# The last layer norm of a MoE layer: product with the gain on VectorE, expert gathers issued first

### What is the reference?

```python
x = layer_norm(ALPHA * x + moe(x, w_router, b_router, wg, wu, wd), ln2_g, ln2_b)

def layer_norm(x, g, b):
    mu = jnp.mean(xf, axis=-1, keepdims=True)
    var = jnp.mean(jnp.square(xf - mu), axis=-1, keepdims=True)
    return ((xf - mu) * lax.rsqrt(var + LN_EPS) * g + b).astype(x.dtype)
```

### Which lines change?

GpSimd issues all eighteen gathers before anything else. It keeps the two operations of one column, and gives up the product with `g2`. VectorE takes that product, and does it and the addition of `b2` one tile behind the statistics.

```diff
         @block.gpsimd
         def _(pool):
-            for t in range(AHEAD):
-                gather(t)
-            step(G.memset(half[:], -0.5))
-            for t in range(NT + 1):
-                if t + AHEAD < NT:
-                    gather(t + AHEAD)
-                if t < NT:
-                    n = tokens(t)
-                    pool.wait_ge(S("ln2_stats"), t + 1)
-                    step(G.tensor_tensor(st[0:n, t, 14:15], st[0:n, t, 13:14], half[0:n], ALU.pow))
-                    G.tensor_scalar(st[0:n, t, 15:16], ..., -1.0, ALU.mult, ALU.mult).then_inc(S("ln2_scale"), 1)
-                if t >= 1:
-                    x = xr[0:tokens(t - 1), t - 1, :]
-                    pool.wait_ge(S("y_normed"), t)
-                    G.tensor_tensor(x, x, g2[0:tokens(t - 1)], ALU.mult).then_inc(S("y_gained"), 1)
+            for t in range(NT):
+                n = tokens(t)
+                for k in range(2):
+                    pool.indirect_dma_start(out=r[k][0:n, t, :], ..., in_=eo_d, ...).then_inc(S(f"r_loaded{t}_{k}"), 16)
+            nc.gpsimd.memset(half[:], -0.5).then_inc(S("half_set"), 1)
+            pool.wait_ge(S("half_set"), 1)
+            for t in range(NT):
+                n = tokens(t)
+                pool.wait_ge(S("ln2_stats"), t + 1)
+                nc.gpsimd.tensor_tensor(st[0:n, t, 14:15], ..., half[0:n], ALU.pow).then_inc(S("ln2_rstd"), 1)
+                pool.wait_ge(S("ln2_rstd"), t + 1)
+                nc.gpsimd.tensor_scalar(st[0:n, t, 15:16], ..., -1.0, ALU.mult, ALU.mult).then_inc(S("ln2_scale"), 1)
 ...
         @block.vector
-            for t in range(NT + LAG):
+            for t in range(NT + 1):
                 if t < NT:
 ...
-                if t >= LAG:
-                    x = xr[0:tokens(t - LAG), t - LAG, :]
-                    dve.wait_ge(S("y_gained"), t - LAG + 1)
-                    V.tensor_tensor(x, x, b2[0:tokens(t - LAG)], ALU.add).then_inc(S("y_ready"), 1)
+                if t >= 1:
+                    n = tokens(t - 1)
+                    x = xr[0:n, t - 1, :]
+                    dve.wait_ge(S("y_normed"), t)
+                    step(V.tensor_tensor(x, x, g2[0:n], ALU.mult))
+                    V.tensor_tensor(x, x, b2[0:n], ALU.add).then_inc(S("y_ready"), 1)
```

More of the change, by code:

```diff
@@ L1801, in combine @@
     S = semaphores(nc, ctx)
-    AHEAD = 3
-    LAG = 3
     with ctx:
@@ L1837, in gather @@
                                                 S(f"r_loaded{t}_{k}"), 16)
-            for t in range(AHEAD):
-                gather(t)
-            step(G.memset(half[:], -0.5))
-            for t in range(NT + 1):
-                if t + AHEAD < NT:
-                    gather(t + AHEAD)
-                if t < NT:
-                    n = tokens(t)
-                    pool.wait_ge(S("ln2_stats"), t + 1)
-                    step(G.tensor_tensor(st[0:n, t, 14:15], st[0:n, t, 13:14], half[0:n], ALU.pow))
-                    G.tensor_scalar(st[0:n, t, 15:16], st[0:n, t, 12:13], st[0:n, t, 14:15], -1.0, ALU.mult, ALU.mult).then_inc(S("ln2_scale"), 1)
-                if t >= 1:
-                    x = xr[0:tokens(t - 1), t - 1, :]
-                    pool.wait_ge(S("y_normed"), t)
-                    G.tensor_tensor(x, x, g2[0:tokens(t - 1)], ALU.mult).then_inc(S("y_gained"), 1)
+            nc.gpsimd.memset(half[:], -0.5).then_inc(S("half_set"), 1)
[3 more added lines that the diff above has]
+                pool.wait_ge(S("ln2_stats"), t + 1)
+                nc.gpsimd.tensor_tensor(st[0:n, t, 14:15], st[0:n, t, 13:14], half[0:n], ALU.pow).then_inc(S("ln2_rstd"), 1)
+                pool.wait_ge(S("ln2_rstd"), t + 1)
+                nc.gpsimd.tensor_scalar(st[0:n, t, 15:16], st[0:n, t, 12:13], st[0:n, t, 14:15], -1.0, ALU.mult, ALU.mult).then_inc(S("ln2_scale"), 1)
         @block.scalar
```

### What did one profiled run look like?

One profiled execution on the slowest core, in us unless ns is written; L12 is line 12 of the kernel. 1 busy time (PEld: TensorE's weight loads), 2 busy tenths in 40 slices (PEclk: granted clock), 3 DMA queues, 4 the chain that ended last, 5 costly groups with the idle time before them and its releaser, 6 DMA issues. The chain is left out here.

```text
span 1520.2 us, 16147 instructions
## 1 busy us (share of the span) xinstructions
PE 1318.4 (87%) x5597; PEld 813.6 (54%) x5597; DVE 775.7 (51%) x1787; ACT 398.4 (26%) x805; POOL 431.7 (28%) x460
## 2 busy tenths in 40 slices
PE   5898899999999999999898997996289999999800
PEld 2566565755656656656654544653156666666500
DVE  0024125778778878988897988333300000000078
ACT  1142424324324224224314212311011111111111
POOL 5103024052151251261055012002231111113487
PEclk9999899999999898999898988575679999999955
DMA  8966645536543443443333333001078766667163
GB/s 272 313 200 210 231 145 179 173 108 201 155 159 123 146 147 112 146 147 108 113 113 122 110 94 118 1 14 29 4 252 301 235 218 234 211 203 250 35 221 121
DMA packets 146265, 238.60 MB, mean 157 GB/s; under 512 B 17211, under 2 KB 117474, under 8 KB 146194
## 3 DMA queue, kind: packets, MB, share of 16 engines
q1 hardware_dynamic: 131298, 197.66, 40.3%
q0 software_dynamic: 10064, 29.16, 5.9%
q10 hardware_dynamic: 4832, 10.88, 2.3%
HBM read 211.38 MB, written 26.29 MB: 156 GB/s over the span
## 5 line engine op out<-in xcount | busy, mean ns | idle before, releaser
L1188 PE MATMUL bank_pair<-win,xT 128*128 128x384 f32 (+7 forms) x1152 | 450.6, 542 | 14.8 <-DMA win<-in_w_in 13.7
L1188 PEld LDWEIGHTS bank_pair<-win,xT 128*128 128x128 f32 (+1 forms) x1152 | 213.3, 193 | 192.0 <-issue 100.9
L897 DVE MAX8 top<-score 128x8 f32<-128x384 f32 (+6 forms) x201 | 174.9, 870 | 4.0
L898 DVE MATCH_REPLACE8 score<-top,score 128x384 f32<-128x384 f32 (+6 forms) x201 | 171.9, 855 | 0.0
L1282 PE MATMUL bank_pair<-w_out,yT 128*128 128x512 f32 (+1 forms) x288 | 131.2, 610 | 0.4 <-ACT yT L623 0.4
L1641 DVE COPY rows<-bank_pair 32x1024 f32<-32x1024 f32 x16 | 19.4, 1212 | 170.3 <-PE bank_pair L1677 170.3
L567 POOL TENSOR_TENSOR small<-small,pexp 128x4 f32<-128x4 f32 (+1 forms) x9 | 9.4, 1049 | 335.9 <-DVE small L1078 335.9
L1677 PE MATMUL bank_pair<-wd,hT 128*128 128x512 f32 (+1 forms) x192 | 98.8, 653 | 0.0
L1551 POOL DMA_INDIRECT xg<-x_rows,ids x32 | 30.1, 941 | 229.1 <-PE bank_pair L1656 215.9
L1282 PEld LDWEIGHTS bank_pair<-w_out,yT 128*128 128x128 f32 (+1 forms) x288 | 52.8, 186 | 74.0 <-issue 72.2
L1142 PE MATMUL bank_pair<-ident,lm 128*128 128x128 f32 (+2 forms) x234 | 43.2, 312 | 45.8 <-ACT lm L733 15.8
(11 more groups left out here) (339 smaller groups left out, 2091.7 us busy)
## 6 DMA issues: line engine op xcount, KB each, us to landing
win<-in_w_in SPq DMA_DIRECT2D x90, 768.0 KB, 4.4
win<-in_w_in SPq DMA_DIRECT2D x18, 1024.0 KB, 5.3
win<-in_w_in SPq DMA_DIRECT2D x18, 840.0 KB, 5.2
win<-in_w_in SPq DMA_DIRECT2D x18, 800.0 KB, 4.6
wg<-in_w_exp_gate SPq DMA_DIRECT2D x12, 1024.0 KB, 6.2
wu<-in_w_exp_up SPq DMA_DIRECT2D x12, 1024.0 KB, 9.4
wd<-in_w_exp_down SPq DMA_DIRECT2D x12, 1024.0 KB, 11.1
expert_rows<-rows ACTq DMA_DIRECT2D x16, 512.0 KB, 3.3
```

Source lines behind the costliest of these rows:

```text
L897: step(V.max(top8[0:n], sc))
L898: step(V.match_replace(sc, top8[0:n], sc, NEG))
L1188: last = mmul(zb[0:n, 0:w], xT[:, kk, 0:n], win[:, i % NWIN, k, 0:w], start=(kk == 0), stop=(kk == KD - 1))
```

### What were the times without the change?

| | before |
|---|---|
| median of three runs | 1520.9 us |
| the three runs | 1512.1, 1520.9, 1523.42 us |
| span of the profiled execution | 1520.2 us |
| `combine`, first gather to the end of the span | 1446.16 to 1520.2 us |
| VectorE busy, 1470 to 1480 us | 9.86 of 10 us |
| GpSimd busy, 1470 to 1480 us | 9.41 of 10 us |
| ScalarE busy, 1470 to 1480 us | 2.44 of 10 us |

### Did it help?

Slower: a run takes 0.55% more time than it did.

| | before | changed |
|---|---|---|
| median of 20 runs each | 1516.9 us | 1525.24 us |
| ratio, changed to before | | 1.0055 (95% interval 1.0031 to 1.008) |
| span of the profiled execution | 1520.2 us | 1517.4 us |
| first gather issued at | 1446.16 us | 1434.86 us |
| `combine`: first gather to the end of the span | 74.04 us | 82.54 us |

What follows compares the result with a forecast made beforehand. The prediction took the chain of waits in the last 74 us to run almost wholly through VectorE. Its terms summed as 13 + 1 - 5 = 9 us slower, for a forecast of 1530 us, with a range of 1520 to 1539 us.

Steps and rivals of the forecast that it cites:

- The main cause: At the first normalized tile: VectorE wants it at 1460.0 us, gets it at about 1473 us, and stands still about 13 us.
- The cycle: VectorE's time per tile in `combine`: loses about 2.1 us of waiting, gains a 1.22 us product, falls to about 6.7 us.
- The size of the gain: Over the last 74 us: with the shorter cycle and nothing else changed, VectorE would be done some 5 us earlier.
- The tail: At the last tile: power operation, bias and ScalarE pass outlast the one product and addition covering them, about 1 us more.
- The way to the other side: In `combine`: gathers issue much faster with nothing between, the stall shrinks to a few us, the shorter cycle wins, about 1516 us.

### Why was the prediction right, and where two of its terms were off?

The forecast was 9 us slower, and the medians of twenty runs lie 8.3 us apart; the stage itself grew by 8.50 us. The forecast time was 1530 us and the measured median 1525.24 us. Most of that gap is the starting point: the forecast added its 9 us to a median of three runs, 1520.9 us, and the median of twenty is 1516.9 us.

**The main cause.** The first power operation of GpSimd stood behind all eighteen gathers, while VectorE, in the changed order, wanted the first normalized tile right after the second tile's statistics. VectorE stood still for 12.64 us. The forecast put this at 13 us, from 0.98 + 0.30 us a gather and a little more for those that VectorE's work slows. That it is the cause is shown by undoing it: with the gathers spread as before and the product left on VectorE, the wait was 0 and the stage took 70.03 us, against 82.54 us changed and 74.04 us before. With fourteen gathers ahead instead of eighteen the wait was 7.70 us and the stage 77.46 us. It takes both halves: with the gathers still first, but product and addition three tiles behind the statistics, the wait was 3.9 us and the stage 72.59 us.

**The cycle.** The forecast said that VectorE's time for a tile in the middle of the stage would fall from 7.49 to about 6.7 us; it fell to 6.67 us. The pair of weighted additions went from 4.68 to 2.60 us, since GpSimd's product no longer held it up, and the product on VectorE cost 1.21 to 1.23 us. The Trainium skill, "SBUF — State Buffer", section "Who interferes with whom", says that a VectorE instruction with two SBUF inputs contends with a GpSimd instruction that reads SBUF, and one with a single input does not (outside the two-port modes). The trace agrees on both: the weighted additions and GpSimd's product took turns, while the statistics beside that product kept their 0.69 and 0.68 us in the run with the gathers first and the product on GpSimd.

**The size of the gain, mis-sized.** The forecast gave the shorter cycle "some 5 us" over the stage. From the second weighted addition on, and without the waits for normalized tiles, VectorE took 1517.12 - 1452.80 - 2.47 = 61.85 us before and 1514.42 - 1441.50 - 12.64 - 1.43 = 58.85 us after, so the gain was 3.0 us. What was held up in the kernel before is in its timeline, pairs of weighted additions at L1881 and additions of `b2` at L1889. Shown is each held row, but of the three pairs of 4.68 us only one:

```profile
1464.29 3.84 DVE L1881 SCALAR_TENSOR_TENSOR xr<-r,w_at,xr 128x1024 f32<-128x1024 f32 x2
...
1485.90 4.68 DVE L1881 SCALAR_TENSOR_TENSOR xr<-r,w_at,xr 128x1024 f32<-128x1024 f32 x2
...
1492.25 3.41 DVE L1889 TENSOR_TENSOR xr<-xr,b 128x1024 f32<-128x1024 f32 x1
...
1495.58 4.79 DVE L1881 SCALAR_TENSOR_TENSOR xr<-r,w_at,xr 128x1024 f32<-128x1024 f32 x2
...
1507.39 2.77 DVE L1889 TENSOR_TENSOR xr<-xr,b 128x1024 f32<-128x1024 f32 x2
...
1512.64 4.48 DVE L1889 TENSOR_TENSOR xr<-xr,b 128x1024 f32<-128x1024 f32 x2 [2.47 <-POOL xr L1855]
```

Against 2.60 us for an undisturbed pair of weighted additions, 1.22 us for one addition of `b2` and 2.44 us for two, they are 14.2 us too long in all. The nine products on VectorE cost 9 x 1.25 = 11.2 us (1.25 us from the start of a product to that of the addition behind it), and 14.2 - 11.2 = 3.0 us. The forecast took the cycle of 7.49 us from the middle of the stage, where a product held up each pair in full; but the pairs of the second and third tiles (2.60 us each) were not held up at all, and that of the fourth by 1.24 us only.

**The tail, of the wrong sign.** The forecast added 1 us for the last tile's wait. That wait is there, 1.43 us, but the kernel before had one of 2.47 us near its end, for GpSimd's product of the last full tile (the last row above), and the change removed it. The changed kernel's rows:

```profile
1511.97 1.21 DVE L1870 TENSOR_TENSOR xr<-xr,g 32x1024 f32<-32x1024 f32 x1 [1.43 <-ACT xr L1843]
1513.21 1.21 DVE L1871 TENSOR_TENSOR xr<-xr,b 32x1024 f32<-32x1024 f32 x1
```

The term is thus -1.04 us, not +1. The forecast priced the new wait and didn't take off the old one.

Put together: 12.64 - 3.0 - 1.04 = 8.6 us against 13 + 1 - 5 = 9 us. The two small terms were each off by about 2 us, in opposite ways. That the sum came closer than its parts was luck.

**The way to the other side.** The forecast named gathers that issue much faster with nothing between them as the way to a faster kernel. They did not: they went on at one each 1.25 us, as before.

**What the change could have brought.** With the gathers spread as before, the product on VectorE and the distance of one tile made the stage 4.0 us shorter than before; over the whole kernel that is 0.26%, and the measured ratio of 0.9974 has an interval (0.994 to 1.0007) that still touches 1. How much of this is due to the product and how much to the distance is not shown, as no run spread the gathers with the product on VectorE three tiles behind. Issuing all gathers first alone, with the product on GpSimd and three tiles of distance, changed the whole time by nothing that can be told from noise (1.0004, 0.9959 to 1.0049), and its stage took 73.22 us. In that setting the move of the product alone made the stage only 0.6 us shorter (72.59 us). All together cost 0.55%. So the parts don't add up; the harm lies in how the gathers' order meets the distance of one tile.

### What carries over to other kernels?

When work is issued "all first" on an engine, ask what else stands in that engine's program order, and how far ahead of its use the first consumer is: the stall is the length of the queue and of the chain behind it, minus the time at which the consumer wants the result. Here, counted from the first gather, the queue ended at 24.12 us, the chain took 2.46 us more, and VectorE wanted the tile at 13.94 us: 24.12 + 2.46 - 13.94 = 12.64 us. When an operation moves between VectorE and GpSimd, count not only its own duration but what it held up beside it: here 1.25 us more on VectorE removed 2.1 us of standing still in a middle tile, but only 1.6 us a tile over the stage (14.2 us over nine tiles). And price a wait as the difference to the one that it replaces.

### What did the runs show of the hardware that was not expected?

The stage with the product on GpSimd had two steady rhythms, with the same instructions on VectorE. With gathers in between, its tile took 7.49 us; with all gathers first 5.80 us, where GpSimd's product ran beside the statistics. That no gather is in between is not enough: in the kernel before, the tile behind the last gather took 1503.17 - 1495.58 = 7.59 us, as GpSimd's product fell on its weighted additions again (4.79 us). The tile ahead of it took 9.68 us, as the addition of `b2` was held up as well (3.41 us). In both rhythms the product spans 3.3 to 3.4 us: 1.1 to 1.2 us until the VectorE instruction that it began beside has ended, and 2.2 us more. Where VectorE stood still it took 2.35 us. So the first part is, as far as the rows show, a wait.

A gather's issue is held up too, by a weighted addition that is under way. Timeline of the run with the gathers spread and the product on VectorE:

```profile
1465.66 2.61 DVE L1868 SCALAR_TENSOR_TENSOR xr<-r,w_at,xr 128x1024 f32<-128x1024 f32 x2
...
1466.03 1.82 POOL L1827 DMA_INDIRECT r<-expert_rows,at_i  x1 [0.16 <-issue]
1468.15 0.94 POOL L1827 DMA_INDIRECT r<-expert_rows,at_i  x1 [0.31 <-issue]
```

The first gather takes 0.87 us longer than the usual 0.95 us, about what was left of the first addition: half of the pair's 2.61 us ends at 1466.96 us, 0.93 us after the gather's start. The gather behind it takes 0.94 us. The pair of additions was not delayed: 2.61 us. That GpSimd waits there to read the gather's indices from SBUF is an inference; no run took it apart.

GpSimd's small power operation was stretched in a like way: it took 0.59 us where VectorE stood still (at 1459.18 us of the changed kernel), and 1.45 us where it began just behind VectorE's product (at 1474.95 us).
